# Homes outside the ring for five early expert chunks, and an eleventh slot in the x half of the normed tiles

## The edit

Chunks get one of three places. `early_home`: the third pair of chunks of the first quad's w1 goes to `work[:, 4:20]`, for which `work` grows from 16 to 20 tiles while `yb`, `wcol` and `wrow` lose their own room; both are issued at the stage's begin, right behind the tables. `late_home`: the last pair of the same w1 goes to `tmp`, as before. `in_hT`: the first chunk of the first quad's w3, and from then on every expert chunk that lies over ten chunks behind the last one of its kind, goes to the x half of `hT`, a slot with a count of loads of its own, so that the other chunks move up in the ring. SyncE now issues the two late homes and the first `in_hT` chunk as soon as the first half of `gather(0)` is signalled, outside the order of the ring. A load into `hT` is laid out as eight rows of 1 KB on each partition, since only half of each row of `hT` is free.

```diff
@@ -200,7 +200,13 @@
                     plan_pieces(1, (1,))
                 elif 0 < g < 3 * QUADS and b < 2:
                     plan_pieces(g, (2 * b, 2 * b + 1))
-        in_tmp = {expert_chunk[0, 0, 3, k]: 4 * k for k in range(2)}
+        early_home = [expert_chunk[0, 0, 2, k] for k in range(2)]
+        late_home = [expert_chunk[0, 0, 3, k] for k in range(2)]
+        in_hT = [expert_chunk[0, 1, 0, 0]]
+        for c in sorted(expert_chunk.values()):
+            if c > in_hT[-1] + SLOTS:
+                in_hT.append(c)
+        home = early_home + late_home + in_hT[:1]
         expert_end = len(chunks)
 
         IN_ORDER = [[("x", n) for n in (6, 7, 8, 1, 2, 3, 5, 4, 0)],
@@ -227,9 +233,15 @@
 
 
         slot_of, load_no, before_it = [], [], []
-        owner, loads, free = [None] * SLOTS, [0] * SLOTS, 0
+        owner, loads, free = [None] * SLOTS, [0] * (SLOTS + 1), 0
         for c, v in enumerate(chunks):
-            if c in in_tmp:
+            if c in in_hT:
+                loads[SLOTS] += 1
+                slot_of.append(SLOTS)
+                load_no.append(loads[SLOTS])
+                before_it.append(in_hT[in_hT.index(c) - 1:in_hT.index(c)] if c != in_hT[0] else [])
+                continue
+            if c in home:
                 slot_of.append(None)
                 load_no.append(None)
                 before_it.append([])
@@ -246,32 +258,45 @@
             free = (free + size) % SLOTS
 
         ring = sb("ring", [P, SLOTS * SLOT])
-        slot_loaded = [sem(f"slot_loaded{i}") for i in range(SLOTS)]
+        slot_loaded = [sem(f"slot_loaded{i}") for i in range(SLOTS + 1)]
         freed = {}
         settled = set()
         issued = [0]
 
         def chunk_tile(c, cols):
             n = chunks[c].shape[1] * chunks[c].shape[2]
-            if c in in_tmp:
-                return tmp[:, in_tmp[c]:in_tmp[c] + 4, :].rearrange("p a c -> p (a c)").rearrange("p (k n) -> p k n", n=cols)
+            if c in in_hT:
+                return hT[:, :, 0:T].rearrange("p (x a) t -> p x a t", a=cols // T)
+            if c in early_home:
+                first = (4, 12)[early_home.index(c)]
+                return work[:, first:first + 8, :].rearrange("p a t -> p (a t)").rearrange("p (k n) -> p k n", n=cols)
+            if c in late_home:
+                first = 4 * late_home.index(c)
+                return tmp[:, first:first + 4, :].rearrange("p a c -> p (a c)").rearrange("p (k n) -> p k n", n=cols)
             return ring[:, slot_of[c] * SLOT:slot_of[c] * SLOT + n].rearrange("p (k n) -> p k n", n=cols)
 
         def wait_chunk(pe, c):
-            if c in in_tmp:
-                pe.wait_ge(S("tmp_loaded"), 32)
+            if c in early_home:
+                pe.wait_ge(S(f"early_home{early_home.index(c)}"), 16)
+                return
+            if c in late_home:
+                pe.wait_ge(S(f"late_home{late_home.index(c)}"), 16)
                 return
             pe.wait_ge(slot_loaded[slot_of[c]], 16 * load_no[c])
 
+        def load_chunk(sp, c):
+            src = chunks[c]
+            if c in in_hT:
+                src = src.rearrange("p x (a t) -> p x a t", t=T)
+            return sp.dma_start(chunk_tile(c, chunks[c].shape[2]), src)
+
         def load_ahead(sp, last, upto=None):
 
 
 
             while issued[0] < (len(chunks) if upto is None else upto):
                 c = issued[0]
-                if c in in_tmp:
-                    sp.wait_ge(S("moe_gather"), 1)
-                    sp.dma_start(chunk_tile(c, chunks[c].shape[2]), chunks[c]).then_inc(S("tmp_loaded"), 16)
+                if c in home:
                     issued[0] += 1
                     continue
                 if before_it[c] and before_it[c][-1] > last:
@@ -279,7 +304,7 @@
                 for b in before_it[c]:
                     if b not in settled:
                         sp.wait_ge(*freed[b])
-                sp.dma_start(chunk_tile(c, chunks[c].shape[2]), chunks[c]).then_inc(slot_loaded[slot_of[c]], 16)
+                load_chunk(sp, c).then_inc(slot_loaded[slot_of[c]], 16)
                 issued[0] += 1
 
 
@@ -1276,15 +1301,15 @@
 
                         @block.sync
                         def _(sp):
-                            load_ahead(sp, at["ada2_mix"][0] + 2, min(in_tmp))
+                            load_ahead(sp, at["ada2_mix"][0] + 2)
                             sp.wait_ge(S("y_spec"), 4)
                             for m in range(2):
                                 sp.dma_start(mix_cond[m], a["cond_rows"][2 + m:3 + m, :].to_broadcast([P, D]))\
                                     .then_inc(S("mix_cond_loaded"), 16)
-                            load_ahead(sp, at["ret_o"][0], min(in_tmp))
+                            load_ahead(sp, at["ret_o"][0])
                             sp.wait_ge(S("mix_tile"), MIX)
                             sp.dma_start(cT[:, :, :], a["ctx2T"]).then_inc(S("ctx_loaded"), 16)
-                            load_ahead(sp, at["ada2_router"][0], min(in_tmp))
+                            load_ahead(sp, at["ada2_router"][0])
 
                         @block.vector
                         def _(dve):
@@ -1515,7 +1540,7 @@
             lam_init = [0.8 - 0.6 * math.exp(-0.3 * l) for l in range(LAYERS)]
 
             beside_experts = b2.enter_context(ExitStack())
-            work = sb("ctx_work", [P, 16, T], beside_experts)
+            work = sb("ctx_work", [P, 20, T], beside_experts)
             stat = sb("ctx_stat", [P, 2, 3, 2], beside_experts)
             lnst_c = sb("ctx_lnst", [P, TT, 2], beside_experts)
             gl_c = sb("ctx_gl", [P, 1], beside_experts)
@@ -1978,7 +2003,7 @@
                 rowsT = sb("rowsT", [P, DT, NS], s)
                 hid = sb("moe_hidden", [P, HIDDEN], s)
                 hidT = hid[:, :].rearrange("p (h c) -> p h c", h=HT)
-                yb = sb("yb", [P, D], s)
+                yb = work[:, 16:20, :].rearrange("p a t -> p (a t)")
                 up = bank[0:2]
                 side = bank[2:4]
 
@@ -2005,8 +2030,8 @@
                 w2_h = over_work[:, 2 * D:3 * D]
                 zeros = over_work[:, 3 * D:3 * D + 512]
                 silu, over_hid = over_work[:, 3 * D + 512:3 * D + 768], over_work[:, 3 * D + 768:4 * D]
-                wcol = work[:, 14, :].rearrange("p (t c) -> p t c", t=TT)
-                wrow = work[:, 15, :]
+                wcol = hid[:, 0:T].rearrange("p (t c) -> p t c", t=TT)
+                wrow = hid[:, T:2 * T]
                 OVER = 1 + 2 * HT
 
                 def if_over(eng):
@@ -2226,6 +2251,13 @@
                             sp.dma_start(sgu_b[h * HD:(h + 1) * HD, :, :, :],
                                          a["sgu_b"][h:h + 1].to_broadcast([HD, LAYERS, 2, P])).then_inc(K("tables"), 16)
                         sp.dma_start(sgu_w[:, :, :, :], a["sgu_wT"]).then_inc(K("tables"), 16)
+                        for n, c in enumerate(early_home):
+                            load_chunk(sp, c).then_inc(S(f"early_home{n}"), 16)
+                        load_ahead(sp, expert_chunk[0, 0, 0, 0] - 1)
+                        sp.wait_ge(S("moe_gather"), 1)
+                        for n, c in enumerate(late_home):
+                            load_chunk(sp, c).then_inc(S(f"late_home{n}"), 16)
+                        load_chunk(sp, in_hT[0]).then_inc(slot_loaded[SLOTS], 16)
                         load_ahead(sp, expert_end - 1)
 
                     @block.scalar
```

## The program it belongs to

```python
# first block, its last step: 32 experts in 4 groups, top 2 in the best group
x = x + gt2 * moe_ffn(h2.reshape(-1, D_MODEL), router_group_w, router_group_b, router_expert_w,
                      router_expert_b, expert_w1, expert_w3, expert_w2).reshape(x.shape)
# expert: (silu(rows @ w1) * (rows @ w3)) @ w2,  D_MODEL = 1024, EXPERT_HIDDEN = 512, all float32
# second block, layer 0, its context side (needs no x)
hc = modulate_2(rms_norm_2(cx, norm1_g[l]), csh1, csc1)
pc = hc @ w
yc = jnp.concatenate([yc_a, yc_b, yc_c, yc_d], axis=-1) @ w_out[l]
cx = cx + cg1 * yc
hc2 = modulate_2(rms_norm_2(cx, norm2_g[l]), csh2, csc2)
cx = cx + cg2 * sq_relu_mlp(hc2, w_ff1[l], w_ff2[l])
```

## Where the time went without the edit

| | before |
|---|---|
| median of 3 runs | 1691.8 us |
| lowest, highest | 1690.99, 1695.21 us |
| the profiled execution | 1691.06 us |
| its span | 1688.9 us |
| TensorE (PE) busy | 1634.2 us, 97% |
| weight loads (PEld) busy | 1218.5 us, 72% |
| VectorE, ScalarE busy | 51%, 21% |
| DMA | 475.17 MB, mean 281 GB/s |
| expert chunk, issue to landing, median | 16.0 us (ring) |

### Its profile

How to read it: one execution, slowest core, us unless ns; L and a number is a source line. 1 busy time by engine, 2 the same in 40 slices (tenths; PEclk the granted TensorE clock), 3 DMA queues, 4 the chain that set the end, 5 groups by cost and what they waited for, 6 DMA issues and landing times. The chain is left out here.

```text
span 1688.9 us, 22688 instructions
## 1 busy us (share of the span) xinstructions
PE 1634.2 (97%) x9454; PEld 1218.5 (72%) x9454; DVE 856.0 (51%) x1772; ACT 346.4 (21%) x746; POOL 0.2 (0%) x4
## 2 busy tenths in 40 slices
PE   6999999999999999999999999999999999999997
PEld 4788887887753656766667667689955687899653
DVE  5499887774134121111011055557878445487755
ACT  4210113123224120010000033522200134122100
POOL 0000000000000000000000000000000000000000
PEclk9999999999999999999999999999999999999999
DMA  9765998576999999999999994233676431227610
GB/s 361 320 235 199 382 374 323 206 290 254 422 400 410 421 420 421 421 421 421 422 421 421 421 390 157 100 120 107 249 296 253 197 110 66 100 100 311 228 59 25
DMA packets 64606, 475.17 MB, mean 281 GB/s; under 512 B 7831, under 2 KB 13368, under 8 KB 15096
## 3 DMA queue, kind: packets, MB, share of 16 engines
q1 hardware_dynamic: 63272, 472.44, 69.5%
q10 hardware_dynamic: 1232, 1.28, 0.3%
HBM read 472.64 MB, written 1.05 MB: 280 GB/s over the span
## 5 line engine op out<-in xcount | busy, mean ns | idle before, releaser
L1571 PE MATMUL bank<-hT,ring 128*128 128x256 f32 x704 | 159.0, 382 | 5.6 <-issue 2.8
L1571 PEld LDWEIGHTS bank<-hT,ring 128*128 128x128 f32 x704 | 131.7, 190 | 39.6 <-issue 13.7
L774 PE MATMUL bank<-hT,ring 128*128 128x256 f32 x672 | 145.7, 379 | 0.0
L774 PEld LDWEIGHTS bank<-hT,ring 128*128 128x128 f32 x672 | 127.7, 190 | 17.8 <-issue 0.5
L2053 PE MATMUL bank<-ring,rowsT 128*32 128x512 f32 x1008 | 117.9, 600 | 0.1
L2857 PE MATMUL bank<-ring,second_work 128*128 128x512 f32 x192 | 97.3, 593 | 1.4 <-DVE tmp L3245 1.4
L1571 PE MATMUL bank<-tmp,ring 128*128 128x256 f32 x384 | 86.5, 382 | 1.6 <-DMA ring<-in_w_ff 1.2
L1571 PEld LDWEIGHTS bank<-tmp,ring 128*128 128x128 f32 x384 | 71.9, 190 | 20.2 <-issue 6.7
L2053 PEld LDWEIGHTS bank<-ring,rowsT 128*32 128x32 f32 x1008 | 28.4, 109 | 63.7 <-issue 61.2
L653 DVE SCALAR_TENSOR_TENSOR ring<-ring,tmp 128x1024 f32<-128x1024 f32 x60 | 71.3, 1220 | 3.0 <-DMA ring<-in_ada_wT 2.8
L2695 PE MATMUL bank<-hT,ring 128*128 128x256 f32 x320 | 71.8, 380 | 0.4 <-PEq L307 0.3
(11 more groups left out here) (575 smaller groups left out, 2606.9 us busy)
## 6 DMA issues: line engine op xcount, KB each, us to landing
ring<-in_expert_w SPq DMA_DIRECT2D x190, 1024.0 KB, 16.0
ring<-in_w_ff SPq DMA_DIRECT2D x64, 1024.0 KB, 12.3
ring<-in_ada_wT SPq DMA_DIRECT2D x23, 2048.0 KB, 9.9
ring<-in_w_ff_pairs SPq DMA_DIRECT2D x32, 1024.0 KB, 8.6
ring<-in_w_in SPq DMA_DIRECT2D x31, 1024.0 KB, 15.3
ring<-in_w_in SPq DMA_DIRECT2D x12, 2048.0 KB, 9.1
ring<-in_ada_w SPq DMA_DIRECT2D x10, 2048.0 KB, 14.0
ring<-in_w_out SPq DMA_DIRECT2D x12, 1024.0 KB, 7.2
```

Of the source, the lines that this page charges most:

```text
L774: mm = pe.matmul(dst, w, x, start=k == 0, stop=k == len(products) - 1)
L1571: mm = pe.matmul(ctx_bank(i)[:, 0:T], w, x, start=part == n == 0, stop=part == parts - 1 and n == len(products) - 1)
```

## Measured

The edit hardly moved the run time (+0.49%).

The kernel became slower: 1699.12 us median of 13 runs against 1690.27 us of before in the same comparison, ratio 1.0049 with a 95% interval of 1.0037 to 1.0061. The profiled execution took 1700.71 us, with a span of 1698.6 us.

What follows compares the result with a forecast made beforehand. Transfers at 421 GB/s bound the expert stage; up to 11.8 us of lead, less 5 us for short rows, left 7 to 12 us against equal waits: about 8 us gained, 1684 us, between 1679 and 1690 us.

Steps and rivals of the forecast that it cites:

- the lead of the transfers: Expert stage's begin: filling the hole moves transfers ahead by up to 11.8 us, and the gain is kept, about 8 us.
- the cost of the short rows: About 21 loads into hT in 1 KB rows: if a tenth slower, 21 x 2.5 us x 0.1 = 5 us given back.
- The transfers set the pace from 414 us on: Expert stage, about 414 to 1,010 us: queue moves 421 GB/s without a gap; TensorE's chunk waits estimated at 7 to 12 us.
- the strongest way to the other side: Loads into hT: 1 KB rows at two thirds rate, 26 us less 12 of lead, 1706 us; slower given 0.08.
- Two chunks before the gather and three at it fill the hole: Hole at 400 us: two more chunks give 5.0 us of transfer, three at 407 instead of 413.8 us give 6.8 us.
- The extra slot does nothing for the rate: Expert stage's transfers: the added slot brings no rate, which is already at its limit of 421 GB/s.
- The tables aren't late and the moved yb costs nothing: Stage's begin: tables are issued first, so aren't late; the moved yb and wcol cost nothing.

## Afterwards

### Why the prediction was wrong

The forecast was 1684 us, 8 us faster; the kernel took 1699.12 us for 1690.27, 8.9 us slower. The two steps that failed are the lead of the transfers, which was taken as kept whole and was almost all handed back (11.8 us forecast, about 2 us left), and the cost of the short rows (5 us forecast, 8.5 us measured). The stage meant below is that of the experts, from 380 to about 1,010 us.

**The main cause is the shape of 21 loads.** The eleventh slot, the x half of hT, is free only in pieces of 1 KB on each partition, so each chunk of 1 MB that goes there moves as 1,024 packets of 1 KB instead of 128 of 8 KB, and the transfers set the pace of the stage. From 600 to 900 us the engines were fully used in both kernels and moved 421 GB/s before and 413 GB/s after:

```profile
600.00:900.00 300.00, 293.10 (x1745) 202.21 (x1744) 41.89 (x88) 27.59 (x61) 0.00 (x0) 1.00 1.01 421
```

```profile
600.00:900.00 300.00, 289.54 (x1713) 199.69 (x1706) 40.84 (x88) 26.52 (x59) 0.00 (x0) 0.99 1.02 413
```

Ten of the 21 loads are issued in this window, so each takes (421 - 413) / 421 x 300 us / 10 = 0.57 us more than the 2.5 us of a chunk (1.05 MB / 421 GB/s); the rates are rounded to 1 GB/s, so it is 0.50 to 0.64 us. All 21 take 12 us more by this, of which 8.5 us reached the stage's last wait for a chunk, as shown below. With the 21 loads alone put into rows of 1 KB, in the old ring and with nothing else changed, the kernel took 1701.52 us against 1691.19 us. With the change whole but hT laid out so that these loads have rows of 8 KB, it took 1689.31 us. That settles the cause from both sides.

The stage can be cut in two at the matmuls behind its last wait for a chunk. The same matmuls in the kernels before, with the homes only, with the slot in rows of 8 KB, with the slot in rows of 1 KB and no early homes, with the rows of 1 KB only, and in the change:

```profile
985.67 3.72 PE L1571 MATMUL bank<-hT,ring 128*128 128x256 f32 x16 [1.42 <-DMA ring<-in_w_in]
984.81 3.72 PE L1593 MATMUL bank<-hT,ring 128*128 128x256 f32 x16 [1.43 <-DMA ring<-in_w_in]
983.84 3.72 PE L1602 MATMUL bank<-hT,ring 128*128 128x256 f32 x16 [1.41 <-DMA ring<-in_w_in]
992.26 3.72 PE L1596 MATMUL bank<-hT,ring 128*128 128x256 f32 x16 [1.43 <-DMA ring<-in_w_in]
993.03 6.71 PE L1579 MATMUL bank<-hT,ring 128*128 128x256 f32 x16 [1.42 <-DMA ring<-in_w_in]
991.63 5.84 PE L1596 MATMUL bank<-hT,ring 128*128 128x256 f32 x16 [0.56 <-DMA ring<-in_w_in]
```

| kernel | stage's first load | from it to these matmuls | from there to the next stage |
|---|---|---|---|
| before | at 380.24 us | 605.4 us | 26.1 us |
| homes only | at 379.27 us | 605.5 us | 26.1 us |
| slot in rows of 8 KB, homes | at 380.42 us | 603.4 us | 26.1 us |
| slot in rows of 1 KB, no early homes | at 380.43 us | 611.8 us | 26.1 us |
| rows of 1 KB only | at 379.14 us | 613.9 us | 29.1 us |
| the change | at 379.99 us | 611.6 us | 28.2 us |

The first length is the pace of the transfers: the rows cost 8.5 us, the slot gives back 2.0 us, the homes nothing, and the change stands at 6.2 us. In the second TensorE waits for no chunk any more: it is 2.1 us longer in the change. Together they are the 8.3 us by which the stage grew. Each row is one profiled execution; the medians of the same kernels, 1691.19, 1691.23, 1689.31, 1697.33 and 1701.52 us and the change's 1699.12 us, rank them alike.

Point by point:

- *The transfers set the pace from 414 us on, and TensorE is held only in short waits.* Right for the stage from 550 us on: slowing 21 loads and nothing else brought its last wait for a chunk 8.5 us later. But the rate is not at its limit from 414 us on. In the kernel before it is 403 GB/s from 450 to 500 us and 412 GB/s from 500 to 550 us, and there the change, with its slower rows, moves no less, 411 and 417 GB/s.
- *Rows of 1 KB run a tenth slower, 21 x 0.25 us = 5 us.* The right mechanism and its sign, mis-sized: the runs showed 0.57 us each, 23% (20 to 26% with the rounding), and 8.5 us in all at the stage's last wait for a chunk, since the six loads issued before 550 us fall where the transfers had room (the other fifteen at 0.57 us make 8.6 us). Nothing in the rows I used had this size, and a guess stood in for it. As the strongest way to the other side I named 50%, which was too much; what lies between was left out.
- *Two chunks before the gather and three at it fill the hole, so the transfers are 11.8 us ahead.* Right up to 430 us: 4.2 MB ahead, 10 us at 421 GB/s. (The second of the two loads before the gather was issued at 413.45 us, not at 413.77, where its row ends.)
- *That lead is kept to the end of the stage.* Wrong, the largest error, and the step that would have spoiled the forecast even without the rows. The homes, the places outside the ring for the five early chunks, are used once. When every ring slot is full, SyncE must wait for the next to come free, and TensorE consumes slowly just then: from 421 to 437 us it works on context tiles (L1596) with only two expert chunks between them, as TensorE's timeline of the kernel after shows:

```profile
421.16 7.17 PE L1596 MATMUL bank<-ring,hT 128*128 128x256 f32 x32
428.26 1.92 PE L2078 MATMUL bank<-tmp,rowsT 128*32 128x512 f32 x16
430.12 7.17 PE L1596 MATMUL bank<-hT,ring 128*128 128x256 f32 x32
```

  After the load at 428.36 us nothing was issued until 438.35 us, and at 440 us 0.95 MB, 2.3 us, were left of the lead. With the homes and no eleventh slot the kernel took 1691.23 us against 1691.19 us. The reading of this, that a lead can't outlast the moment when every lasting slot is full, and that one-time room is no part of these, fits all the runs.
- *The extra slot does nothing for the rate, which is at its limit.* The rate did stay at 421 GB/s with the slot in rows of 8 KB, but leaving the slot out of the sum was wrong, though small: it raises the lead that can be kept by about one chunk. From 380 to 600 us 85.4 MB were loaded with it and 84.3 MB before. With rows of 8 KB the kernel was faster than before, 1689.31 for 1691.19 us, ratio 0.998 with an interval of 0.9961 to 0.9999, which only just leaves out no change, and the stage 2.0 us shorter.
- *The tables aren't late and the moved yb costs nothing.* Right as far as the time shows: with the homes and the moved yb, but no eleventh slot, the kernel took 1691.23 us against 1691.19 us.

One more cost was not in the forecast. Near the stage's end TensorE waited for chunks three times within 8 us, and its granted clock fell meanwhile. The timeline of TensorE after, in front of the sixteen matmuls shown above:

```profile
986.65 1.06 PE L2100 MATMUL bank<-hT,moe_hidden 128*32 128x512 f32 x8 [1.61 <-DMA hT<-in_expert_w]
989.14 1.94 PE L2100 MATMUL bank<-ring,moe_hidden 128*32 128x512 f32 x8 [1.42 <-DMA ring<-in_expert_w]
```

The windows of the kernel after at this place:

```profile
985.00:992.00 7.00, 3.42 (x21) 0.73 (x18) 2.94 (x9) 3.28 (x8) 0.00 (x0) 0.80 1.01 417
992.00:998.00 6.00, 6.00 (x20) 4.91 (x20) 0.57 (x4) 0.47 (x2) 0.00 (x0) 0.67 1.02 423
```

The sixteen matmuls took 5.84 us for 3.72, so 2.1 us went to the clock's lower level of 1.2 GHz, and with the rows of 1 KB only they took 6.71 us, 3.0 us more. That these waits bring the clock down is not shown. With the slot in rows of 1 KB and no early homes TensorE waited in the same three places, 1.82, 1.42 and 1.43 us, and kept the full clock: it was granted 1.00 from 985 to 998 us, and the sixteen matmuls took 3.72 us.

Against the forecast's sum, a gain of 11.8 - 5 = 6.8 us, the stage lost 8.3 us. Of these 15 us, the lead that wasn't kept makes about 10, the rows 3.5 and the clock 2.

The Trainium skill, page "DMA: Bandwidth & Descriptors", section "Specifications", gives 512 B as the least transfer for line rate. The measurement decides otherwise here: rows of 1 KB, twice that, took about 23% longer than rows of 8 KB. The same page of the Trainium skill, section "Why small descriptors are slow (HBM only)", names a fixed overhead of about 3 cycles per packet beside one cycle for 32 bytes; an estimate from this overhead alone is 35/32 for 1 KB against 259/256 for 8 KB, some 8% longer. The sign agrees, the size measured is two and a half to three times that.

### What to carry to other kernels

Where transfers set the pace, ask of every new place in SBUF how long its contiguous rows are, before asking how much it holds: here a slot that saved 2 us by its room cost 8.5 us by its rows, and a layout with the halves one after the other cost nothing. Count such a cost only where the transfers have no room left: the first six of the 21 loads fell in a stretch where they had some, and cost little. Count a head start not at the moment it is gained but at the fullest moment of the buffers behind it; room that is used once gives a lead that is handed back there. A guess for the one disputed factor deserves a range of its own, from no cost to the worst, and not a single value.

### What the runs showed of the hardware that was not expected

Rows of 1 KB from HBM took about 0.57 us more for 1 MB than rows of 8 KB, at a DMA share of 1.02 against 1.01: the engines look just as busy, and the GB/s and the count of packets tell the difference. It didn't matter where the rows lay: scattered over half of hT or packed in reverse order in a ring slot, the rate from 600 to 900 us was 413 GB/s.

The granted clock goes with the time from run to run: in the kernel after 0.997 at 1693.25 us and 0.986 at 1709.81 us. The kernel before shows the same in its 31 runs beside the experiments, 0.996 at 1688.00 us and 0.988 at 1702.79 us. Single runs of one kernel lie some 15 us apart, more than any effect here, so only medians are compared.
